# One output-bias product per pass, nine ring buffers, and 4.5 MB of the thirty-first expert kept in place

**Profiler page.** How to read it: one execution, slowest core, us unless ns; L and a number is a source line. 1 busy time by engine, 2 the same in 40 slices (tenths; PEclk the granted TensorE clock), 3 DMA queues, 4 the chain that set the end, 5 groups by cost and what they waited for, 6 DMA issues and landing times.

```text
span 1187.1 us, 14447 instructions
## 1 busy us (share of the span) xinstructions
PE 1152.2 (97%) x5828; PEld 502.5 (42%) x5828; DVE 285.9 (24%) x741; ACT 217.6 (18%) x454; POOL 33.4 (3%) x70
## 2 busy tenths in 40 slices
PE   7999999999999999999999999999999999999996
PEld 6874877753333333333333333333333333333332
DVE  1368666662111111111111111111111111111122
ACT  1345654411111111111111111111111111111112
POOL 1000222100000000000000000000000000000000
PEclk9999999999999999999999999999999999999998
DMA  8525202599999999999999999999999999999994
GB/s 336 194 97 199 90 1 78 203 343 409 402 425 429 426 430 427 430 427 430 428 428 428 428 428 428 429 428 429 428 428 430 428 430 426 428 426 428 427 427 179
DMA packets 34753, 430.82 MB, mean 363 GB/s; under 512 B 3990, under 2 KB 4166, under 8 KB 8476
## 3 DMA queue, kind: packets, MB, share of 16 engines
q1 hardware_dynamic: 33468, 428.14, 85.9%
q0 software_dynamic: 528, 1.02, 0.3%
q10 hardware_dynamic: 720, 1.15, 0.3%
HBM read 429.23 MB, written 1.06 MB: 362 GB/s over the span
## 4 chain that ended last, share of the span: by engine, by line
PE 83%; DMA 8%; DVE 6%; ACT 2%; issue 1%; POOLq 0%; POOL 0%; DVEq 0%; SPq 0%; ACTq 0%
PE bank L1447 33%; PE bank L1462 18%; DMA pool<-in_exp_w 7%; PE bank L1031 5%; PE bank L1421 5%; PE bank L1041 3%; PE bank L1498 2%; PE bank L1331 2%; PE bank L1433 2%; PE bank L1490 2%; DVE pool L2140 2%; DVE pool L2135 2%; DVE pool L2137 1%; PE bank L1415 1%; PE bank L1206 1%; PE bank L1221 1%
## 5 line engine op out<-in xcount | busy, mean ns | idle before, releaser
L1447 PE MATMUL bank<-ring,pool 128*64 128x512 f32 x1216 | 272.0, 594 | 0.6 <-DMA ring<-in_exp_w 0.6
L1447 PE MATMUL bank<-pool 128*64 128x512 f32 x832 | 187.7, 594 | 2.1 <-DMA pool<-in_exp_w 1.3
L1447 PEld LDWEIGHTS bank<-ring,pool 128*64 128x64 f32 x1216 | 85.7, 137 | 178.1 <-issue 174.4
L1462 PE MATMUL bank<-ring,pool 128*64 128x512 f32 x604 | 135.7, 595 | 1.2 <-DMA ring<-in_exp_w 1.2
L2121 DVE TENSOR_SCALAR pool<-pool 128x128 f32<-128x128 f32 x64 | 19.4, 346 | 427.2 <-PE bank L1447 427.2
L1447 PEld LDWEIGHTS bank<-pool 128*64 128x64 f32 x832 | 58.5, 137 | 123.5 <-issue 118.8
L922 ACT ACTIVATE pool<-pool 128x512 f32<-128x512 f32 x32 | 20.2, 632 | 458.1 <-DVE pool L2133 458.1
L1462 PE MATMUL bank<-pool 128*64 128x512 f32 x420 | 95.1, 595 | 0.7 <-DMA pool<-in_exp_w 0.7
L2133 DVE TENSOR_SCALAR pool<-bank 128x512 f32<-128x512 f32 x32 | 22.1, 692 | 301.3 <-PE bank L1447 301.3
L1462 PEld LDWEIGHTS bank<-ring,pool 128*64 128x64 f32 x604 | 41.8, 137 | 92.1 <-issue 89.2
L1031 PE MATMUL bank<-pool,ring 128*128 128x256 f32 x272 | 61.2, 387 | 6.9 <-DMA ring<-in_w_in_C 6.9
(11 more groups left out here) (307 smaller groups left out, 932.2 us busy)
## 6 DMA issues: line engine op xcount, KB each, us to landing
ring<-in_exp_w SPq DMA_DIRECT2D x113, 2048.0 KB, 27.8
pool<-in_exp_w SPq DMA_DIRECT2D x75, 2048.0 KB, 29.7
pool<-in_exp_w SPq DMA_DIRECT2D x5, 1024.0 KB, 8.7
ring<-in_w_out SPq DMA_DIRECT2D x2, 2048.0 KB, 7.8
ring<-in_w_in_A SPq DMA_DIRECT2D x1, 2048.0 KB, 13.3
ring<-in_w_in_B SPq DMA_DIRECT2D x1, 2048.0 KB, 7.6
ring<-in_w_in_D SPq DMA_DIRECT2D x1, 2048.0 KB, 13.3
ring<-in_w_in_H SPq DMA_DIRECT2D x1, 2048.0 KB, 7.9
```

Of the source, the lines that this page charges most:

```text
L1447: last = mm(bank[4 + g][hp, :], lhs, row(k % 2)[:, o:o + 512], start=False, stop=(k == KD - 1), skip_group_check=(k < 2))
L1462: last = mm(bank[b][SLOTS * hf:SLOTS * hf + SLOTS, :], hidden[:, k % 4, SLOTS * (k // 4):SLOTS * (k // 4) + SLOTS], w[:, 512 * hf:512 * hf ...
```

**Starting point.**

| what | value |
|---|---|
| time, median of 3 (lowest to highest) | 1189.48 us (1188.77 to 1189.75) |
| profiled execution: time / span | 1188.94 / 1187.1 us |
| TensorE (PE) busy | 1152.2 us, 97% |
| VectorE / ScalarE / GpSimd busy | 285.9 / 217.6 / 33.4 us |
| moved by DMA | 430.82 MB, mean 363 GB/s |
| 440 to 700 us: PE busy, DMA share, GB/s | 259.0 of 260 us, 1.01, 429 |
| granted TensorE clock | 0.996 of full speed |

**Computes.**

```python
h = x @ w1[e] + b1[e]                       # 1024 -> 2 x 1024
g, u = minimum(h[:, :1024], 7), clip(h[:, 1024:], -7, 7)
y_e = ((u + 1) * (g * sigmoid(1.702 * g))) @ w2[e] + b2[e]
x2 = layer_norm(2 ** 0.25 * x + sum_e gate[:, e] * y_e)
```

**Change tried.** The output bias is no longer added expert by expert. The gates of all experts are turned once per pass, and one set of four products (gates times b2) adds all output biases to banks 0 to 3 ahead of the last two experts; b2 is loaded twice for that. The tenth buffer becomes a fixed place: expert 30 (counted from 0) has its first two pieces and a quarter of its last fetched ahead. The loop turns over three experts, ten times. The first piece of w2 in the first expert now frees its buffer in halves, the last pieces of w2 come in parts, and in the last two experts one combine moves between the halves of a piece. Some semaphores are merged, and two small orders in the routing are exchanged.

```diff
-GROUP = 5
-NBUF = 10
-ROUNDS = 3
-LOADS = 19
-FIXED_E = 25
+GROUP = 3
+NBUF = 9
+ROUNDS = 2
+LOADS = 21
+FIXED_E = 30
...
-               (True, 0), (True, 1), (False, o_xT))
+               (True, 0), (True, 1))
+        fixed_q1 = view(o_xT, 2, 2 * F)
...
-        stream = [r for r in read_order if r != (FIXED_E, 0)]
+        stream = [r for r in read_order if r not in ((FIXED_E, 0), (FIXED_E, 1))]
...
-                sp.dma_start(w2b[0][:, 0:2], ew2[e][q - 4][:, 0:2]).then_inc(s_row[0], 16)
+                sp.dma_start(w1b[0][:, 0], ew1[e][q][:, 0]).then_inc(s_row[0], 16)
                 used(it0, 0)
-                sp.dma_start(w2b[0][:, 2:4], ew2[e][q - 4][:, 2:4]).then_inc(s_buf[0], 16)
-                first = NBUF + 1
+                sp.dma_start(w1b[0][:, 1], ew1[e][q][:, 1]).then_inc(s_buf[0], 16)
+                for n in range(NBUF + 1, NBUF + 4):
+                    used(it0, n - NBUF)
+                    load(n, *stream[n])
+                e, q = stream[NBUF + 4]
+                sp.wait_ge(s_w1h, half0 + 1)
+                sp.dma_start(w1b[4][:, 0], ew1[e][q][:, 0]).then_inc(s_row[1], 16)
+                used(it0, 4)
+                sp.dma_start(w1b[4][:, 1], ew1[e][q][:, 1]).then_inc(s_buf[4], 16)
+                first = NBUF + 5
                 per, rounds = 6 * GROUP, (6 * FIXED_E - first) // (6 * GROUP)
                 with sp.Fori(0, rounds) as g:
-                    for j in range(1, per + 1):
+                    for j in range(5, per + 5):
                         used(it0 + g * GROUP + j // 6, j % 6)
                         load(NBUF + j, g * GROUP + (NBUF + j) // 6, (NBUF + j) % 6)
                 for n in range(first + per * rounds, len(stream)):
                     e, q = stream[n - NBUF]
                     used(it0 + e, q)
                     e, q = stream[n]
-                    if n == len(stream) - 1:
-                        for i, rows in enumerate((slice(0, 2), slice(2, 3), slice(3, 4))):
-                            sp.dma_start(w2b[n % NBUF][:, rows], ew2[e][q - 4][:, rows]).then_inc(s_row[i], 16)
-                    elif (e, q) == (FIXED_E, 5):
-                        sp.dma_start(w2b[n % NBUF][:, 0:3], ew2[e][1][:, 0:3]).then_inc(s_buf[n % NBUF], 16)
+                    parts = {(NE - 2, 5): ((s_buf[n % NBUF], 0, 2), (s_row[1], 2, 3)),
+                             (NE - 1, 4): ((s_buf[n % NBUF], 0, 2), (s_row[2], 2, 4)),
+                             (NE - 1, 5): ((s_row[0], 0, 2), (s_row[3], 2, 3), (s_row[4], 3, 4))}
+                    if (e, q) in parts:
+                        for signal, r0, r1 in parts[e, q]:
+                            sp.dma_start(w2b[n % NBUF][:, r0:r1], ew2[e][q - 4][:, r0:r1]).then_inc(signal, 16)
                     else:
...
-            load(9, 1, 3)
+            sp.dma_start(fixed_q1, ew1[FIXED_E][1]).then_inc(s_fixed, 16)
...
+            def all_gates_turned(p):
+
+                act.wait_ge(s_gpt, p + 1)
+                for c in range(NCH):
+                    last = A(all_gT[c][2 * NE:], bank[6][2 * NE:, P * c:P * c + P], ACT.Copy, scale=small[2 * NE:, 13:14])
+                last.then_inc(s_gpe, 1)
...
-            pe.wait_ge(s_al, 1)
-            residual(0)
             place, base_of_c1 = (bank[6][:, NE * i:NE * i + NE] for i in range(2))
             total = bank[4][:, 0:NE]
             pe.wait_ge(s_msk, 1)
             mm(place, tri0, msk[:, 0], start=True, stop=True)
             mm(base_of_c1, ones, msk[:, 0], start=True, stop=False)
             mm(total, ones, msk[:, 0], start=True, stop=False)
+            pe.wait_ge(s_al, 1)
+            residual(0)
             pe.wait_ge(s_msk, 2)
...
-            def out_biases(it, b):
+            def next_biases(it):
 
                 pe.wait_ge(s_esel, it + 2)
-                gp = slice(2 * NE, 3 * NE)
-                for hf in range(2):
-                    mm(bank[b][SLOTS * hf:SLOTS * hf + SLOTS, :], esel[gp], bias[gp, 512 * hf:512 * hf + 512], start=True,
-                       stop=False)
-
-            def all_biases(it):
-
-                pe.wait_ge(s_gtev, it + 1)
-                out_biases(it, 6)
                 bias_rows((1,))
                 pe.wait_ge(s_htev, it + 1)
                 bias_rows((0,)).then_inc(s_esu, 1)
 
+            def turn_all_gates():
+
+                pe.wait_ge(s_moe, 2)
+                for c in range(NCH):
+                    for g in (2, 3):
+                        last = mm(bank[6][NE * g:NE * g + NE, P * c:P * c + P], gatex[:, c, 0:NE], ident, start=True, stop=True)
+                last.then_inc(s_gpt, 1)
+
+            def all_out_biases():
+
+                for c in range(NCH):
+                    for hf in range(2):
+                        gp = slice(NE * (2 + hf), NE * (3 + hf))
+                        mm(bank[2 * c + hf][:, :], all_gT[c][gp], bias[gp, 512 * hf:512 * hf + 512], start=False, stop=False,
+                           skip_group_check=True)
...
-            def expert(it, loaded, half_used=False):
+            def expert(it, loaded, p, half_used):
 
                 pe.wait_ge(s_xs, it + 1)
                 first_layer(loaded, it, half_used)
                 gather_next(it + 1)
+                if half_used:
+                    pe.wait_ge(s_gpe, p + 1)
                 turn_gates(it, 6)
                 turn_hidden(it)
                 gather_turn(it + 2)
-                all_biases(it)
-                for h in range(2):
-                    second_layer_half(h, loaded, hT, 6)
+                next_biases(it)
+                pe.wait_ge(s_gtev, it + 1)
+                second_layer_half(0, loaded, hT, 6, half_used)
+                second_layer_half(1, loaded, hT, 6)
 
             def last_two(a, b, base, p):
 
@@ -1543,30 +1575,35 @@
                 turn_gates(a, 6)
                 turn_hidden(a)
                 gather_turn(a + 2)
-                all_biases(a)
+                next_biases(a)
                 pe.wait_ge(s_xs, b + 1)
                 first_layer(of_b, None)
+                pe.wait_ge(s_gtev, a + 1)
                 second_layer_half(0, of_a, hT, 6)
                 turn_hidden(b)
                 turn_gates(b, 7)
-                out_biases(b, 5)
-                second_layer_half(1, of_a, hT, 6)
+                second_layer_half(1, of_a, hT, 6, rest=p * 32 + 32)
                 pe.wait_ge(s_htev, b + 1)
-                second_layer_half(0, of_b, xs, 5)
+                row = of_b(4)
+                for j in range(2):
+                    w2_row(j, xs, 5, row(j))
                 pe.wait_ge(s_yev, a + 2)
                 combine(0, False)
                 combine(1, False, last_to=s_comb)
+                pe.wait_ge(s_row[2], p * 16 + 16)
+                for j in range(2, 4):
+                    last = w2_row(j, xs, 5, row(j))
+                last.then_inc(s_w2, 1)
                 w = w2b[nth[NE - 1, 5] % NBUF]
-                for i, rows in enumerate(((0, 1), (2,), (3,))):
+                for i, rows in ((0, (0, 1)), (3, (2,)), (4, (3,))):
                     pe.wait_ge(s_row[i], p * 16 + 16 if i else p * 32 + 32)
                     for j in rows:
-                        last = w2_row(4 + j, xs, 5, w[:, j], j == 3)
+                        last = w2_row(4 + j, xs, 5, w[:, j])
                 last.then_inc(s_w2, 1)
                 pe.wait_ge(s_gtev, b + 1)
 
             residual(1)
-            pe.wait_ge(s_bias, 48)
-            pe.wait_ge(s_zero, 1)
+            pe.wait_ge(s_bias, 64)
             pe.wait_ge(s_moe, 1)
...
+                turn_all_gates()
                 with pe.Fori(0, FIXED_E // GROUP) as g:
                     for m in range(GROUP):
-                        expert(p * NE + g * GROUP + m, pieces_of(None, m, base + g * (16 * ROUNDS), p * 32 + 16), m == 0)
-                for e in range(FIXED_E, NE - 2):
-                    expert(p * NE + e, pieces_of(e, e, base))
+                        expert(p * NE + g * GROUP + m, pieces_of(None, m, base + g * (16 * ROUNDS), p * 32 + 16), p, m == 0)
+                all_out_biases()
                 last_two(p * NE + (NE - 2), p * NE + (NE - 1), base, p)
```

More of the change, by code:

```diff
@@ L305, in encoder_kernel @@
         esel = view(carve(SLOTS), SLOTS)
+        all_gT = (kst[:, C_ONES:C_ONES + P], hot[:, 0:P])
         gsel = view(carve(NCH * P), NCH, P)
@@ L402, in rows @@
             return wide(lnb[:, o:o + P], 2)
-        s_x = sem("x_loaded")
         s_xT = [sem(f"xT_half{i}_loaded") for i in range(2)]
@@ L412, in encoder_kernel @@
         s_wout = sem("w_out_loaded")
-        s_late = sem("ln1_rows_loaded")
+        s_late = sem("x_and_ln1_rows_loaded")
         s_rw = sem("router_weights_loaded")
@@ L496, in encoder_kernel @@
         s_w1 = sem("w1_piece_used")
-        s_w1h = sem("first_row_of_w1_used")
+        s_w1h = sem("first_rows_of_piece_used")
         s_gsum = sem("gate_half_summed")
@@ L509, in encoder_kernel @@
         s_finp = sem("last_x2_half_ready")
```

(72 more changed lines are left out.)

**After the run.** The edit cost 0.56% of the run time.

The changed kernel takes 1196.62 us (median of six, 1194.05 to 1197.81) against 1189.35 us before: a ratio of 1.0056, 95% interval 1.0045 to 1.0068, so 7.3 us slower. The profiled execution took 1197.45 us, its span 1195.7 us.

A forecast was written before the change was run, and what follows sets the result against it. The stream sets the pace until the thirtieth expert's fourth piece lands at 1110.6 us; then TensorE works 69.8 us to 1180.4 instead of 1174.5 us, closing 12.6 us unchanged. The 5.9 us, slightly discounted, gave 1194.5 us, range 1188 to 1198 us.

The forecast's parts named there:

- the data kept in place come too late: Fixed data moved to the thirty-first expert, ring one buffer shorter: 2.25 pieces more, 11.0 us, pass before the thirtieth's fourth piece.
- The last experts are TensorE's: From the thirtieth expert's fourth piece on, TensorE works without a wait for 69.8 us, ending at 1180.4 us.
- the fourth piece of the thirtieth expert: Weight piece TensorE waits for near the end; predicted to land at 1110.6 us instead of 1101.3 us.
- the second layers: In the closing TensorE work: 7.0 us for the thirtieth expert's; 17.3 us for the last two, with turns and a combine.
- the gain: Expert stage: two 64x512 products fewer per expert, 34.4 us busy time in all, partly shared; only makes TensorE wait more.
- its sum: TensorE's work from the thirtieth expert's fourth piece to the end of the second layers, added up to 69.8 us.
- the turns and biases of an expert: Step before an expert's second layer in the closing TensorE work, put at 4.6 us.
- first layers: First layers of experts 31 and 32 in the closing TensorE work, 14.4 us each.
- The stream's start: Around the first expert: hole closed, about 2.1 us gained, some 0.4 us lost to gate turning; 1.7 us earlier landing.
- the decisive piece: The thirtieth expert's fourth piece, predicted to land at 1101.3 + 11.0 - 1.7 = 1110.6 us.
- the hole at 297 to 302 us: Gap in the weight stream, about 2.1 us, to be filled by sending half a piece earlier.
- turning all gates: Turning the gates of all experts was to cost the stream some 0.4 us of its gain.

**Why the prediction was right, and which of its terms were not.**

**The main cause, named rightly: the data kept in place come too late.** From 400 us on the stream moves 427 to 429 GB/s, so an expert's six pieces take 29.3 us, while TensorE needs 28.1 us. The lead of the weights over TensorE, which the buffers filled beforehand give, therefore shrinks by about 1.2 us per expert (an estimate from these two times), and data kept in place add to it only where they are used. The change made one buffer of the ring into kept data and moved all of the kept data to the thirty-first expert: 2.25 pieces, 11.0 us, more pass through the ring ahead of the end of the thirtieth. In the changed kernel TensorE's waits begin at 869 us, and its first thirty experts take 852.25 us instead of 842.85 us. With the same nine buffers and the same 4.5 MB belonging to the twenty-fifth expert, the waits end at 936 us, just before these data come into use; the thirty take 843.9 us and the kernel 1187.84 us instead of 1196.62 us. That run decides it, for its first expert too began later than in the kernel before (at 275.78 us in the profile, against 274.23 us). The loss of the tenth buffer and the rest of the change are thus not what costs time: with the early place the kernel is even slightly faster than before (ratio 0.9970 to 0.9993).

**The last experts are TensorE's: right.** The prediction had TensorE work without a wait from the fourth piece of the thirtieth expert on, for 69.8 us; it was 69.6 us. Computing the new output-bias products four times lengthened this stretch by 5.1 us, just the 5.15 us that the added products took. So the parts into which the last weights are cut, and the combine moved between them, had no wait to fill.

**The late place alone costs nothing as long as it fits into the waits behind it.** These waits are the room in which a late landing is free. Moving the 2.5 MB of the kernel before to the thirty-first expert, with ten buffers, put that piece's landing back by 7.2 us in the profile, 2.0 us of them from a later first expert in that execution. The stretch from there to the end of the second layers shrank from 73.1 to 68.7 us, which swallowed 4.4 us, and the time was 1189.78 against 1189.32 us. The change's 11.0 us are well over that room. In the changed kernel the stretch is 69.6 us: the 68.7 us, plus 1.9 us of new output-bias products, less the 1.0 us of the old ones that stood alone in the last two experts.

**The output bias: the reason was wrong.** The prediction said that taking the products out of the experts leaves TensorE less work, only that the stream would eat the gain; its sum has 4.6 us for the turns and biases of an expert, 0.6 us less than the 5.2 us in the trace before. There is no gain to eat: but for the 1.0 us in the last two experts, their 34.4 us of busy time ran beside the other bias products. With the products left out of the kernel before, its stretch of bias products stayed at 1.83 us, the expert at 28.1 us, and the kernel at 1190.28 against 1189.27 us (ratio 0.9994 to 1.0018). In the changed kernel turns and biases took 5.2 us again. That the sum still came out within 0.2 us is luck: these two errors of 0.6 us were made up for by first layers 0.3 and 0.5 us shorter and second layers 0.4 us shorter than predicted. The Trainium skill, page "TensorE: Matmul & The Clock Gate", section "Part 3: Packing small matmuls — row/col tiling", says that products with a contraction of 32 in different groups of rows of the array run at the same time; the trace agrees, with starts 0.01 to 0.02 us apart.

**The stream's start: wrong by 3.0 us.** The prediction had the decisive piece land 1.7 us earlier than the bytes alone would have it (the hole at 297 to 302 us closed, less 0.4 us for turning all gates), at 1110.6 us. It landed at 1113.6 us. The hole did close, but the first expert started 3.0 us later, and from 230 to 330 us the stream moved 1.1 MB less than before. Just ahead of that start TensorE ran at the lower of its two clocks (granted clock 0.50, 1.2 GHz), which it did not in the profile before. Turning all gates delayed nothing there: it filled a wait for ScalarE, which fell from 0.84 to 0.28 us. These 3.0 us are about what separates the predicted 1194.5 us from the 1197.45 us of the profiled execution (the median is 1196.62 us). How much of it the change itself brings is open: with the old order of the residual products the kernel took 1195.40 us (ratio to before 1.0026 to 1.0063, against 1.0045 to 1.0068 of the changed kernel), and its profile showed the low clock as well. With the early place and the old order together it took 1186.40 us.

The forecast of slower, and the time within its range, thus rest on the place of the kept data and on TensorE's work behind the last wait, both borne out by runs.

**What to carry to other kernels.**

When a stream is slightly slower than the engine that it feeds, data fetched ahead are lead: put them early enough that the lead does not run out ahead of them for long, and not so close to the end that the engine must work off its last stages after the last wait. (Per kernel two places were run here, one at the twenty-fifth or twenty-sixth expert and one at the thirty-first; where the best one lies is not shown.) Add up the existing waits behind a landing before pricing its delay, since only the lateness beyond them shows (here 4.4 us were free). And before removing small matmuls, look in the timeline whether they start together with others; their busy time may be worth nothing.

**What the runs showed of the hardware.**

In the changed kernel the granted clock fell to 0.50 of full speed, 1.2 GHz of 2.4, for several us ahead of the first expert. No wait of TensorE there was longer than 0.69 us, and it was running 128x32 products just before. Its stretches (TensorE busy and records, weight loads, VectorE, ScalarE, GpSimd, granted clock, DMA share, GB/s):

```profile
264.00:266.00 2.00, 2.00 (x14) 2.00 (x13) 1.53 (x6) 0.22 (x2) 0.00 (x0) 0.61 0.96 401
266.00:268.00 2.00, 2.00 (x5) 0.97 (x5) 1.86 (x6) 1.21 (x2) 0.00 (x0) 0.50 0.97 418
268.00:270.00 2.00, 2.00 (x6) 0.97 (x4) 0.00 (x0) 0.39 (x1) 0.00 (x0) 0.50 0.73 180
270.00:272.00 2.00, 2.00 (x6) 1.27 (x7) 1.19 (x8) 0.00 (x0) 1.11 (x3) 0.69 0.95 369
```

In the profile of the kernel before, the clock stayed at 1.00 here. Over all eight profiles it fell in three of the five with the old order of the residual products and in all three with the new one. Where it stayed at 1.00 the first expert began at 273.8 and 274.2 us, where it fell at 275.8 to 277.2 us. The times of the kernel before scatter from 1188.5 to 1193.7 us over all its runs; that the clock makes this scatter is not shown. What decides whether it falls was not found.

The stream held one rate with its 16 DMA engines full: from 400 to 1000 us every stretch of 100 us of the kernels before and after, and of those with the kept data moved, lies at 427 to 429 GB/s, with nine or ten buffers, and whether or not TensorE waited. The Trainium skill, page "Perfetto Trace Analysis", section "Roofline", gives about 435 GB/s for the 16 DMA engines of one core; the trace agrees to 2%.
